# Reordering the first half of a gated convolution and state-space mixer, with a two-operation convolution

**Profile.** The page is one execution under the profiler, slowest core; times in us unless marked ns, Lnnn a source line. Parts: engine busy times, 40 slices in busy tenths (PEclk is TensorE's granted clock), DMA queues, the critical chain, the costliest instruction groups (busy, mean ns, idle before and its releaser), DMA issues.

```text
span 1702.5 us, 19799 instructions; the slowest of 8 cores (1689.0 to 1702.5 us)
## 1 busy us (share of the span) xinstructions
PE 1462.2 (86%) x7136; PEld 669.1 (39%) x7136; DVE 731.5 (43%) x1224; ACT 408.6 (24%) x574; POOL 90.1 (5%) x168
## 2 busy tenths in 40 slices
PE   4998978867997899997749999976699969999964
PEld 1444434323443344443314444432244434444421
DVE  1686334583357221143551213438625642113437
ACT  2113123111324211123221112321032341112322
POOL 1000000000001000000000000000000000000000
PEclk9999989977999899998879999988799989999977
DMA  8985612203722478401489662031154208660022
GB/s 137 141 159 94 153 37 74 44 1 62 118 50 50 82 126 137 85 5 24 112 192 175 122 108 48 1 100 19 38 99 87 57 25 144 111 114 16 1 67 82
DMA packets 29679, 140.26 MB, mean 82 GB/s; under 512 B 2832, under 2 KB 11024, under 8 KB 18832
## 3 DMA queue, kind: packets, MB, share of 16 engines
q0 software_dynamic: 17696, 106.96, 37.0%
q1 hardware_dynamic: 11888, 32.03, 5.6%
HBM read 235.45 MB, written 10.49 MB: 144 GB/s over the span
## 4 chain that ended last, share of the span: by engine, by line
PE 66%; DVE 20%; issue 5%; DMA 5%; POOL 1%; ACT 1%; DVEq 1%; SPq 0%; POOLq 0%; ACTq 0%
PE psall L476 30%; PE psall L494 17%; DVE arena L845 6%; PE psall L582 4%; PE psall L615 3%; DVE arena L876 3%; DVE arena L863 3%; DMA arena<-x_t 2%; PE psall L532 2%; PE psall L584 2%; PE psall L620 2%; PE psall L624 2%; DVE arena L1078 1%; PE psall L541 1%; DMA arena<-ple_w_in 1%
## 5 line engine op out<-in xcount | busy, mean ns | idle before, releaser
L476 PE MATMUL psall<-arena 128*128 128x512 bf16 x2816 | 619.5, 383 | 50.8 <-DMA arena<-ffn_w_in 22.4
L476 PEld LDWEIGHTS psall<-arena 128*128 128x128 bf16 x2816 | 276.5, 99 | 389.6 <-issue 65.7
L1052 DVE TENSOR_TENSOR arena<-arena,psall 128x512 bf16<-128x512 f32 x176 | 120.9, 687 | 443.4 <-ACT arena L734 426.0
L494 PE MATMUL psall<-arena 128*128 128x512 bf16 x1408 | 309.9, 381 | 0.0
L734 ACT ACTIVATE arena<-psall 128x512 f32<-128x512 f32 x176 | 105.1, 597 | 489.7 <-PE psall L476 445.2
L494 PEld LDWEIGHTS psall<-arena 128*128 128x128 bf16 x1408 | 137.1, 98 | 161.7 <-issue 1.9
L686 ACT ACTIVATE arena<-arena 128x1024 bf16<-128x1024 f32 x64 | 67.6, 1057 | 249.8 <-DVE arena L863 248.0
L863 DVE SCALAR_TENSOR_TENSOR arena<-arena,psall 128x1024 f32<-128x1024 f32 x48 | 58.5, 1219 | 151.7 <-PE psall L494 150.6
L845 DVE TENSOR_TENSOR arena<-arena 128x16 f32<-128x16 f32 (+8 forms) x188 | 98.6, 525 | 20.5 <-ACT arena L729 2.8
L882 DVE SCALAR_TENSOR_TENSOR arena<-arena 128x1024 f32<-128x1024 f32 x64 | 82.2, 1285 | 51.1 <-POOL arena L378 51.1
L459 PE MATMUL psall<-arena 128*128 128x128 bf16 x384 | 32.9, 236 | 71.8 <-ACT arena L691 71.8
(11 more groups left out here) (117 smaller groups left out, 974.0 us busy)
## 6 DMA issues: line engine op xcount, KB each, us to landing
arena<-ffn_w_in POOLq DMA_DIRECT2D x44, 1024.0 KB, 10.6
arena<-ffn_w_out POOLq DMA_DIRECT2D x8, 1536.0 KB, 20.0
arena<-ffn_w_out POOLq DMA_DIRECT2D x8, 1280.0 KB, 17.4
arena<-x SPq DMA_DIRECT2D x16, 512.0 KB, 9.0
arena<-mix_w_g_ssm POOLq DMA_DIRECT2D x8, 1024.0 KB, 9.4
out<-arena SPq DMA_DIRECT2D x16, 512.0 KB, 2.8
arena<-mix_w_g_conv POOLq DMA_DIRECT2D x8, 768.0 KB, 7.3
arena<-x_t POOLq DMA_DIRECT2D x4, 1024.0 KB, 13.1
```

What stands on the lines that cost most here:

```text
L476: ins = pe.matmul(bank(key, h), lhsT=w[:, k, 256 * h + fl * 128:256 * h + fl * 128 + 128], rhs=XT[:, k, th * 512:(th + 1) * 512], start=k ...
L494: ins = pe.matmul(bank(key, h), lhsT=H[:, k, s * 128:(s + 1) * 128], rhs=WOUT[:, k, h * 512:(h + 1) * 512], start=k == 0, stop=k == NF - 1)
L1052: free(dve.tensor_tensor(H[:, f, th * 512:(th + 1) * 512], TMPA[u % 2], bank(key, 1), ALU.mult), key)
```

**Old kernel.**

| | before |
|---|---|
| time, median of 3 | 1704.73 us |
| the profiled execution | 1703.55 us, span of its slowest core 1702.5 us |
| TensorE (PE) busy | 1462.2 us, 86% |
| VectorE (DVE) busy | 731.5 us, 43% |
| ScalarE (ACT) busy | 408.6 us, 24% |
| chain of waits that ended last | PE 66%, DVE 20%, issue 5%, DMA 5% |

**Reference program.**

```python
def token_mixer(h, w_in, conv_w, conv_b, conv_w_out, lam_re, lam_im, log_step,
                b_re, b_im, c_re, c_im, d_skip, w_glu, w_out):
    proj = h @ w_in
    cb, cc, ch, su, g_conv, g_ssm = jnp.split(proj, [...], axis=-1)   # 512 x 4, 1024 x 2
    z = causal_depthwise_conv(cc * ch, conv_w, conv_b)                # 3 taps along the sequence
    y_conv = (cb * z) @ conv_w_out
    s = s5_scan(su.reshape(bsz, seq, SSM_GROUPS, SSM_GROUP), ...)     # 32 groups, 64 complex states
    s = jax.nn.gelu(s)
    ga, gb = jnp.split(s @ w_glu, 2, axis=-1)
    y_ssm = ga * jax.nn.sigmoid(gb)
    merged = jax.nn.sigmoid(g_conv) * y_conv + jax.nn.sigmoid(g_ssm) * y_ssm
    return merged @ w_out
```

**Modification.** The list of units is reordered: cc(1) and cb(0) come ahead of the first quarter e(0), then each tile's cc and the cb of the tile before it are followed by one quarter; nine gate units instead of five precede the first y. `rotate_out` follows the gate units gc(0..3, 1) on VectorE and not cb units. The convolution's tile VV has ten slots; ScalarE fills slots 0 and 1 with the shifted slots 8 and 9 and a carried column, so that each of the two taps is one operation over 8 slots. VectorE's copies of su and ut go to ScalarE too, as do the carried columns.

```diff
--- before.py
+++ after.py
@@ -43,10 +43,9 @@
 
     gc = [("gc", ft, th) for ft in range(NM) for th in range(2)]
     out = [("su", s) for s in range(8)] + cc(0) + [("ut", q) for q in range(4)]
-    out += [("cc", 1, 0), ("e", 0), ("cc", 1, 1), ("e", 1), ("cb", 0, 0), ("e", 2), ("cb", 0, 1), ("e", 3)]
-    out += cc(2) + cb(1) + cc(3) + cb(2) + cb(3) + gc[:5]
-    out += [("y", 0), gc[5], ("y", 1), gc[6], ("y", 2), gc[7], ("y", 3), gc[8], ("st", 0), gc[9], ("st", 1), gc[10]]
-    out += [("st", 2), ("st", 3), gc[11]]
+    out += cc(1) + cb(0) + [("e", 0)] + cc(2) + cb(1) + [("e", 1)] + cc(3) + cb(2) + [("e", 2)] + cb(3) + [("e", 3)]
+    out += gc[:9] + [("y", 0), gc[9], ("y", 1), ("y", 2), gc[10], ("y", 3), ("st", 0), ("st", 1), gc[11]]
+    out += [("st", 2), ("st", 3)]
     for ft, th in MIX_UNITS:
         if ft >= NM:
             out.append(("gc", ft, th))
@@ -203,7 +202,7 @@
     mo = max(mo, XBo + 4 * KB)
     XB = [view(XBo + 2 * KB * i, BF16, [1024]) for i in range(2)]
     CW = misc([4, 4])
-    VH = misc([4, 8])
+    VH = misc([2, 4, 2])
     SC = misc([16, 2])
     RHO = misc([16])
     P128 = misc([2, 16])
@@ -211,10 +210,10 @@
     DSK = misc([32])
     LNS = [misc([6]) for _ in range(2)]
     HALFPI = misc([1])
-    VV1o = mo
+    ZZ1o = mo
     SM = misc([22, 16])
     PW = misc([2, 16, 9])
-    mo = VV1o + 4160
+    mo = ZZ1o + 4160
     TO = mo
     TMPA = [misc([512]) for _ in range(2)]
     EPS4 = misc([1])
@@ -239,8 +238,8 @@
     TR = [view(R1o + 48 * KB + 4 * KB * i, F32, [4, 2, 128]) for i in range(2)]
     SBF = view(R1o + 56 * KB, BF16, [16, 2, 128])
     CBZ = view(R1o + 64 * KB, BF16, [4, 1024])
-    VV = [view(R1o + 72 * KB, F32, [8, 129]), view(VV1o, F32, [8, 129])]
-    ZZ = [view(R1o + 72 * KB + 4160 + 4 * KB * i, F32, [8, 128]) for i in range(2)]
+    VV = [view(R1o + 72 * KB + 5 * KB * i, F32, [10, 128]) for i in range(2)]
+    ZZ = [view(R1o + 82 * KB, F32, [8, 128]), view(ZZ1o, F32, [8, 128])]
     M1 = [view(R1o + o * KB, F32, [1024]) for o in (16, 20, 72, 76, 80, 84)]
     WMO = view(R1o, BF16, [8, 1024])
     MT = [view(R1o + 24 * KB + 4 * KB * i, F32, [2, 512]) for i in range(2)]
@@ -747,7 +746,7 @@
             for key in mixer_order():
                 kind, full_key = key[0], (key[0], m) + key[1:]
                 b0, b1 = bank(full_key, 0), bank(full_key, 1)
-                if kind == "su" and key[1] % 2 == 0:
+                if kind == "su":
                     full(act, full_key)
                     free(act.activation(out=SU4[:, :, key[1], :], in_=b0.rearrange("p (g j) -> p g j", g=32),
                                         func=AF.Copy), full_key)
@@ -766,9 +765,15 @@
                             wait_freed(act, ("cb", m, ct - 2, 1))
                         if m == 0 and ct == 0:
                             act.wait_ge(s_bc, 48)
-                        act.activation(out=ZZ[ct % 2], in_=VV[ct % 2][:, :, 1:129], func=AF.Identity,
+                        v = VV[ct % 2]
+                        act.activation(out=v[:, 0:2, 1:128], in_=v[:, 8:10, 0:127], func=AF.Copy)
+                        act.activation(out=v[:, 0:2, 0], in_=VH[:, m, ct, :], func=AF.Copy)
+                        if m == 0:
+                            act.activation(out=VH[:, 1, ct, :], in_=v[:, 8:10, 127], func=AF.Copy).then_inc(s_a, 1)
+                            act.wait_ge(s_a, ct + 1)
+                        act.activation(out=ZZ[ct % 2], in_=v[:, 2:10, :], func=AF.Identity,
                                        bias=CW[:, ct, 3:4], scale=CW[:, ct, 2:3]).then_inc(s_z0, 1)
-                elif kind == "ut" and key[1] % 2 == 0:
+                elif kind == "ut":
                     q = key[1]
                     full(act, full_key)
                     free(act.activation(out=UT[:, 8 * q:8 * q + 8, :].rearrange("p a b -> p (a b)"),
@@ -1102,53 +1107,36 @@
 
         def conv(m, ct):
 
+
             v, z = VV[ct % 2], ZZ[ct % 2]
             for th in range(2):
                 wait_freed(dve, ("cc", m, ct, th))
-            cp(v[:, :, 0], VH[:, ct, :])
             dve.wait_ge(s_z0, 4 * m + ct + 1)
-            w1, w0 = CW[:, ct, 1:2], CW[:, ct, 0:1]
-            for o, i, w in ((z[:, 1:8, :], v[:, 0:7, 1:129], w1), (z[:, 0, :], v[:, 7, 0:128], w1),
-                            (z[:, 2:8, :], v[:, 0:6, 1:129], w0), (z[:, 0:2, :], v[:, 6:8, 0:128], w0)):
-                chain(dve.scalar_tensor_tensor(out=o, in0=i, scalar=w, in1=o, op0=ALU.mult, op1=ALU.add))
-            cp(VH[:, ct, :], v[:, :, 128])
+            for r, k in ((1, 1), (0, 0)):
+                chain(dve.scalar_tensor_tensor(out=z, in0=v[:, r:r + 8, :], scalar=CW[:, ct, k:k + 1], in1=z,
+                                               op0=ALU.mult, op1=ALU.add))
 
         def mixer(m):
             for key in mixer_order():
                 kind, full_key = key[0], (key[0], m) + key[1:]
                 b0, b1 = bank(full_key, 0), bank(full_key, 1)
-                if kind == "su" and key[1] % 2 == 1:
-                    full(dve, full_key)
-                    free(dve.tensor_copy(SU4[:, :, key[1], :], b0.rearrange("p (g j) -> p g j", g=32)), full_key)
-                elif kind == "cc":
+                if kind == "cc":
                     ct, th = key[1:]
                     full(dve, full_key)
                     dve.wait_ge(s_silu, (2 * m + 1) * 44 + 8 * m + 2 * ct + th + 1)
-                    free(dve.tensor_tensor(VV[ct % 2][:, 4 * th:4 * th + 4, 1:129], b0.rearrange("p (a b) -> p a b", a=4),
+                    free(dve.tensor_tensor(VV[ct % 2][:, 2 + 4 * th:6 + 4 * th, :], b0.rearrange("p (a b) -> p a b", a=4),
                                            TMPA[th].rearrange("p (a b) -> p a b", a=4), ALU.mult), full_key)
-                elif kind == "ut" and key[1] % 2 == 1:
-                    q = key[1]
-                    full(dve, full_key)
-                    free(dve.tensor_copy(UT[:, 8 * q:8 * q + 8, :].rearrange("p a b -> p (a b)"), b0.bitcast(BF16)), full_key)
-                    if q == 3:
-                        conv(m, 0)
                 elif kind == "e":
                     rotate_in(m, key[1])
-                    if key[1] == 1:
-                        conv(m, 1)
                 elif kind == "cb":
                     ct, th = key[1:]
+                    if ct == 0 and th == 0:
+                        conv(m, 0)
                     full(dve, full_key)
                     free(dve.tensor_tensor(CBZ[:, ct, th * 512:(th + 1) * 512], b0,
                                            ZZ[ct % 2][:, 4 * th:4 * th + 4, :].rearrange("p a b -> p (a b)"), ALU.mult), full_key)
-                    if (ct, th) in ((1, 0), (1, 1), (2, 0), (2, 1)):
-                        rotate_out(m, 2 * ct - 2 + th)
-                    if (ct, th) == (1, 1):
-                        conv(m, 2)
-                    if (ct, th) == (2, 0):
-                        conv(m, 3)
-                    if (ct, th) == (3, 0):
-                        carry(m)
+                    if th == 1 and ct < 3:
+                        conv(m, ct + 1)
                 elif kind == "gc":
                     ft, th = key[1:]
                     full(dve, full_key)
@@ -1159,6 +1147,10 @@
                         o = TMPA[th]
                     free(dve.scalar_tensor_tensor(out=o, in0=TMPA[th], scalar=1.0, in1=b1, op0=ALU.add, op1=ALU.mult),
                          full_key)
+                    if ft < 4 and th == 1:
+                        rotate_out(m, ft)
+                    if ft == 3 and th == 1:
+                        carry(m)
                 elif kind == "st" and key[1] % 2 == 1:
                     full(dve, full_key)
                     if key[1] == 1:
```

**Outcome.** Change in run time: -2.5%.

The kernel after takes 1662.82 us against 1704.81 us for the kernel before in the same comparison: a ratio of 0.9745, 95% interval 0.9725 to 0.9764, so 42 us less. One of the four executions after ran in the chip's slower state (1715.0 us, with one die at a lower granted clock) and is left out of the ratio. The profiled execution took 1662.09 us, its slowest core's span is 1661.0 us.

What follows compares the result with a forecast made beforehand. The prediction took VectorE to bound the mixer's first half; with lighter taps and the turnings back moved into the gate units, gs units start near 420, not 445.7 us: 25 us a pass, 50 in two, giving 1654 us, 1638 to 1676.

Steps and rivals of the forecast that it cites:

- the mixer's first half: Mixer, first cc product to first gs unit, 137.3 us: waits for VectorE, as TensorE needs only some 90 us for its matmuls.
- The taps: Convolution on VectorE: four taps, 3.31 us and two copies a tile become two operations of about 2.7; four tiles give 5 us.
- waiting for ScalarE: In each convolution tile: 1 us of VectorE waiting for ScalarE, counted within the 14 us a tile takes VectorE.
- The term that was too large: Whole mixer pass: gs units start near 420, not 445.7 us, so 25 us a pass, 50 in two.
- a tile on VectorE: Mixer's first half: quarter of 7.6 us, two cc and two cb products, taps and waiting make 14 us, against 11 on TensorE.
- a pair of gate products with a turn back: Gate units on VectorE: four such pairs, 5.9 us each, follow the last quarter's end at 380 us.
- the last turn back's end: Among the gate units on VectorE: four pairs of gate products, each with a turn back, end at 404 us.
- the 16 us: End of the mixer pass: after the last turn back at 404, remaining y and st units bring the gs units near 420.
- The strongest way to slower: Mixer tiles: TensorE, waiting 3 us in each, runs throughout at half rate; a tile takes 22 us, total about 1720 us.

**Why the prediction was right, and which term was too large.**

The prediction was 1654 us, from 1638 to 1676; 1662.8 came.

**The main cause.** The gate units of the mixer could not start until VectorE had made the last cb product, and the four turnings back (`rotate_out`) stood ahead of that product on VectorE. Put among the gate units, where TensorE was busy for all 49.0 us and VectorE for only 8.8, they cost little: with them moved alone the gate stretch took 0.4 us more in the first pass and 0.6 in the second. That one move, with the old order and the old convolution, took the kernel from 1704.6 to 1674.4 us, 30 of the 42 us. With all the rest of the change and each turning back in front again, behind its own quarter, it took 1687.7 us, 25 us more than with the whole change; three of the four then stood ahead of the last cb product.

**What bounds the stretch.** The prediction said that VectorE, not TensorE, set the mixer's first half, the stretch from the first cc product to the first gate unit. In the kernel before it does: less VectorE work ahead of the last cb product shortened it nearly one for one (16.6 us less work, 15.7 us less time with the turn back moved alone; 3.0 and 2.9 us with the two-operation taps alone). The same TensorE work is there in all the kernels. The whole change took 28.2 us of VectorE work out and only 22.5 us of time, so VectorE's idle time in the stretch rose from 18.7 to 24.4 us. The longest wait behind the first cc product (8.97 us) is this one, before the second tile's first product, for ScalarE's copy of a cc unit:

```profile
328.59 0.69 DVE L1127 TENSOR_TENSOR arena<-psall,arena 128x512 f32<-128x512 f32 x1 [8.97 <-ACT arena L759]
```

So in the kernel after the start of the stretch hangs on TensorE and ScalarE, and only what follows it on VectorE.

**The taps.** The prediction put their gain at 5 us a pass on VectorE, with 1 us per tile given back in waiting for ScalarE. The gain came, and about half of the waiting. VectorE's own time for a tile, copies and gaps included, went from 4.12 us (341.93 to 346.05 us in the profile of before) to 2.85 us, 5 us in four tiles. But the two-operation form needs two shifted slots that ScalarE writes first, and in two of the four tiles VectorE waited 1.05 and 1.33 us for ScalarE, where with the four operations put back in the changed kernel it waited 0.27. Undone alone in the changed kernel the two-operation taps cost 4 us over both passes; made alone in the old kernel they gave 8. The four operations and the two go over the same 2048 elements (896, 128, 768 and 256, or twice 1024), so the 0.64 us between 3.31 and 2.67 us is the price of two instructions, 0.32 us each with the wait between them. The mean times by size in the profile of before say what it is made of:

```profile
L1113 DVE SCALAR_TENSOR_TENSOR arena<-arena 128x896 f32<-128x896 f32 x4 | 4.6, 1151 | 0.7 <-DVE arena L854 0.7
L1113 DVE SCALAR_TENSOR_TENSOR arena<-arena 128x768 f32<-128x768 f32 x4 | 4.1, 1018 | 0.4
L1113 DVE SCALAR_TENSOR_TENSOR arena<-arena 128x256 f32<-128x256 f32 x4 | 1.9, 485 | 0.4
L1113 DVE SCALAR_TENSOR_TENSOR arena<-arena 128x128 f32<-128x128 f32 x4 | 1.4, 351 | 0.4
```

From 128 to 896 elements the time grows by 800 ns, 1.04 ns an element, which leaves 0.22 us that does not depend on size; 256 and 768 elements give the same. The other 0.10 us of the 0.32 is the gap to the next operation in the chain. The Trainium skill, on its page "VectorE: DVE Perf Modes", section on the TRN2 errata, says that a VectorE operation on SBUF pays a fixed cost whatever its size and gives (N + 151) / 0.96 ns for an addition of two fp32 tensors; an estimate from that page would be 0.16 us for each instruction saved. The trace agrees that there is a fixed cost; for this three-operand form it shows 0.22 us, and 0.32 us in a chain where each operation waits for the one before.

**The order of the units.** The cc, cb and e order with the su and ut copies moved to ScalarE is worth some 7.6 us, by the step from the kernel with the turn back moved alone (1674.4 us) to the changed kernel with the old four-operation convolution (1666.8 us). What it does is seen in the trace: the last block-input quarter stands behind the last cb product, so that some 7 us of VectorE work no longer precede the gate units; against that the first quarter starts 28.5 us after the first cc product, not 17.8, as a second cc tile, a cb pair and two convolutions come first. How much of the 7.6 us the copies on ScalarE make was not tried by itself and stays open.

**The term that was too large.** The prediction counted 25 us a pass, 50 in two, and 42 came; from the first cc product to the first gs unit the two passes of the profiled executions gave 22.3 and 21.3 us. It followed VectorE to the end of the last turn back and added 16 us from there to the first gs unit. Up to the last turn back its steps held: a tile on VectorE was put at 14 us and took 14.0 and 14.3, a pair of gate products with a turn back at 5.9 and took 5.85 (6.2 once), and the last turn back's end at 95.6 us after the first cc product, where it came at 96.6 in the first pass and 97.1 in the second. The step that failed is the last one, the 16 us: they were 18.4 and 19.2.

The way there was not the one that set the time either. TensorE waited for no turn back: from the first gate unit on it was busy without a break for 49.2 us in the first pass, and the y unit that uses the last turn back began at 418.70 us, 11 us after that turn back had ended (407.69). The gate, y and st units had taken TensorE 49.0 us in the kernel before too. By the prediction's own figures the last cb product ends 7.6 us, a quarter, ahead of the last quarter's end, which leaves 47.6 us to its first gs unit. So of the 3.4 us that the first pass is longer than predicted, 1.6 are this stretch, and 1.8 are gate units that began later than its figures give.

In that stretch TensorE ran in part at half rate, after as before. The view of short stretches of the first pass after shows it, cut near the borders of units: a gate unit, a y unit, the next y unit, and the next gate unit's first eight matmuls (columns as length, TensorE, weight loads, VectorE, ScalarE, GpSimd busy with counts, granted clock, DMA share, GB/s). Below it are the first records of these units.

```profile
404.81:407.50 2.69, 2.69 (x15) 1.19 (x13) 2.38 (x4) 0.00 (x0) 0.00 (x0) 1.00 0.97 183
407.50:410.90 3.40, 3.40 (x29) 1.85 (x27) 1.80 (x7) 3.12 (x5) 0.53 (x1) 1.00 0.22 46
410.90:414.56 3.66, 3.66 (x21) 1.52 (x20) 0.52 (x1) 0.77 (x2) 0.00 (x0) 0.50 1.21 215
414.56:417.83 3.27, 3.27 (x9) 1.20 (x9) 0.00 (x0) 1.08 (x2) 0.00 (x0) 0.52 0.98 160
```

```profile
404.81 1.90 PE L581 MATMUL psall<-arena 128*128 128x512 bf16 x8
406.55 1.03 PE L583 MATMUL psall<-arena 128*128 128x512 bf16 x4
407.41 0.22 PE L594 MATMUL psall<-arena 128*128 128x128 bf16 x1
...
410.42 0.23 PE L594 MATMUL psall<-arena 128*128 128x128 bf16 x1
...
414.56 3.44 PE L581 MATMUL psall<-arena 128*128 128x512 bf16 x8
417.83 1.03 PE L583 MATMUL psall<-arena 128*128 128x512 bf16 x4
418.70 0.22 PE L594 MATMUL psall<-arena 128*128 128x128 bf16 x1
```

The eight matmuls of 512 columns took 3.27 us up to the next record at a granted clock of 0.52, where the eight at 404.81 took 1.74 at 1.00; and the y unit before them, in which the clock fell, took 4.14 us (410.42 to 414.56), where the one before it took 3.01. That is some 2.7 us of the first pass. The kernel before lost some 1.5 us of the same kind, in one gate unit behind its first y unit, so this parts the two kernels by about 1 us there. In the second pass two gate units among the y units ran so (their first eight matmuls took 3.32 and 3.38 us) and one in the kernel before (3.57 us).

**The strongest way to slower** was that TensorE would run at half rate through every tile, because it waits in each. It did not: the granted clock of the first half rose from 0.82 to 0.90. TensorE's waits there fell from 33.4 to 16.3 us, and the same matmuls took 49.5 us and not 54.9, so that 5.4 of the 22.5 us won in the first pass (3.8 of 23.3 in the second) are a higher clock. It went with shorter waits: where the turn back alone was moved, the busy time fell too, to 51.4 us. That the shorter waits raised the clock is a reading of these profiles; no run changed the one without the other.

**What to carry to other kernels.**

When one engine feeds a handover (here the last cb product on VectorE) and another waits for it, list what stands ahead of the handover on the feeding engine that is not needed for it, and move it behind, to where the waiting engine has work of its own and the feeding one is idle: in this kernel 16.6 us of work moved was 15.7 us of time per pass. Count only what really stands ahead of the handover: of four pieces put back, the three ahead of it cost 13.8 us in the first pass, and the one behind it, with the work around it, held up a later unit by 1.6 us. Ask also which engine sets the time once the handover is early; behind it here it was TensorE, with 49 us of its own work that no VectorE time could shorten. Fewer, larger operations save their fixed cost on the bounding engine, and part of it is lost again if another engine must prepare their operand first.

**What the runs showed of the hardware that was not expected.**

TensorE's granted clock fell from full to half rate, 2.4 to 1.2 GHz, with no idle time in front of it that the profile shows: in the changed kernel's first pass it was 1.00 from 407.50 to 410.90 us and 0.50 from 410.90 on, within a y unit, and TensorE counts as busy throughout from 404.81 to 417.83 us. Ends of matmuls are modelled in the profile, so short idle times between small matmuls may not show. What TensorE did before the fall was y units, each of 24 matmuls with 128 columns in 3.0 us, around one gate unit whose 12 matmuls have 512 columns. The clock was back at 1.00 from 417.83, behind eight matmuls of 512 columns at the half rate. The kernel before shows the same after its first y unit: eight matmuls of the next gate unit took 3.43 us there at 415.06, and 1.90 us in the gate unit at 422.35. The Trainium skill, on its page "TensorE: Matmul & The Clock Gate", Part 1, has two rates and ties the lower one to an idle TensorE; the trace agrees at the long wait ahead of the gate units (10.11 us of waiting, then a clock of 0.51 for the next 3.32 us), and the fall among the y units is one without such a wait.
